# Last stage of a hybrid attention and mixture-of-experts layer: the two expert rows of a token are added on TensorE, and the scaling moves to ScalarE

### Which function is being tuned?

```python
out = jax.ops.segment_sum(ys * row_w[:, None], row_tok, num_segments=T)   # two expert rows for each token
h = layer_norm(ALPHA * h + ffn, ln3_g[l], ln3_b[l])                       # ffn is that out

def layer_norm(x, g, b):
    mu = jnp.mean(x, -1, keepdims=True)
    var = jnp.mean(jnp.square(x - mu), -1, keepdims=True)
    return (x - mu) * lax.rsqrt(var + LN_EPS) * g + b
```

### What was edited?

Four products with the identity matrix on TensorE add the two rows of each token in PSUM (psS, two buffers of 128x1024). DVE adds that sum to ALPHA times h in one instruction, takes the statistics, and then subtracts the mean and multiplies by the gain. ACT multiplies by the reciprocal deviation. POOL computes the power and adds the bias.

```diff
@@ gpsimd
-            for t in range(NT + 2):
+            for t in range(NT + 1):
                 if t < NT:
-                    pool.wait_ge(first_added, t + 1)
-                    nc.gpsimd.tensor_tensor(h2_at(t), h2_at(t), pair[t][:, 1, :], ALU.add).then_inc(both_added, 1)
-                if 0 <= t - 1 < NT:
-                    rsqrt_of_variance(("out", t - 1))
-                if t - 2 >= 0:
-                    pool.wait_ge(scaled, t - 1)
-                    nc.gpsimd.tensor_tensor(h2_at(t - 2), h2_at(t - 2), gb1[:, 1, :], ALU.add).then_inc(out_ready, 1)
+                    rsqrt_of_variance(("out", t))
+                if t:
+                    pool.wait_ge(scaled, t)
+                    nc.gpsimd.tensor_tensor(h2_at(t - 1), h2_at(t - 1), gb1[:, 1, :], ALU.add).then_inc(out_ready, 1)
@@ scalar
             nc.scalar.copy(psT[:, :, :], gb1[:, 0, :].rearrange("p (b n) -> p b n", b=2)).then_inc(g_in_psum, 1)
+            for t in range(NT):
+                n = LN_NO["out", t]
+                actq.wait_ge(centred, t + 1)
+                actq.wait_ge(rstd_ready, n + 1)
+                nc.scalar.activation(h2_at(t), h2_at(t), ACT.Copy, scale=rstd[:, n:n + 1]).then_inc(scaled, 1)
@@ vector
-            for t in range(NT + 2):
-                if t < NT:
-                    dve.wait_ge(ld_pair[t], 16)
-                    V.scalar_tensor_tensor(h2_at(t), h2_at(t), ALPHA, pair[t][:, 0, :], ALU.mult, ALU.add).then_inc(first_added, 1)
-                if 0 <= t - 1 < NT:
-                    n = LN_NO["out", t - 1]
-                    r = n % 2
-                    dve.wait_ge(both_added, t)
-                    V.bn_stats(stats[:, r, 0, :], h2_at(t - 1)[:, 0:512])
-                    settle(V.bn_stats(stats[:, r, 1, :], h2_at(t - 1)[:, 512:D]))
-                    settle(V.bn_aggr(mv[:, r, :], stats[:, r, :, :]))
-                    V.tensor_scalar(var[:, n:n + 1], mv[:, r, 1:2], LN_EPS, None, ALU.add).then_inc(var_ready, 1)
-                if t - 2 >= 0:
-                    n = LN_NO["out", t - 2]
-                    h = h2_at(t - 2)
-                    dve.wait_ge(rstd_ready, n + 1)
-                    settle(V.tensor_scalar(h, h, mv[:, n % 2, 0:1], rstd[:, n:n + 1], ALU.subtract, ALU.mult))
-                    V.tensor_tensor(h, h, g_psum, ALU.mult).then_inc(scaled, 1)
+            for t in range(NT):
+                n = LN_NO["out", t]
+                r, h = n % 2, h2_at(t)
+                dve.wait_ge(pair_summed, t + 1)
+                V.scalar_tensor_tensor(h, h, ALPHA, psS[:, t % 2, :], ALU.mult, ALU.add).then_inc(added, 1)
+                dve.wait_ge(added, t + 1)
+                V.bn_stats(stats[:, r, 0, :], h[:, 0:512])
+                settle(V.bn_stats(stats[:, r, 1, :], h[:, 512:D]))
+                settle(V.bn_aggr(mv[:, r, :], stats[:, r, :, :]))
+                V.tensor_scalar(var[:, n:n + 1], mv[:, r, 1:2], LN_EPS, None, ALU.add).then_inc(var_ready, 1)
+                V.scalar_tensor_tensor(h, h, mv[:, r, 0:1], g_psum, ALU.subtract, ALU.mult).then_inc(centred, 1)
@@ tensor, behind the item loop
+            for t in range(NT):
+                pe.wait_ge(ld_pair[t], 16)
+                if t >= 2:
+                    pe.wait_ge(added, t - 1)
+                elif t == 0:
+                    pe.wait_ge(rows_done, 1)
+                for c in range(2):
+                    for k in range(TOP_K):
+                        ins = mm(psS[:, t % 2, c * 512:(c + 1) * 512], ident[:, :], pair[t][:, k, c * 512:(c + 1) * 512], start=(k == 0), stop=(k == TOP_K - 1))
+                ins.then_inc(pair_summed, 1)
```

More of the change, by code:

```diff
@@ L316, in build_program @@
         ld_h2, st_out, g_in_psum, out_ready = sem("ld_h2"), sem("st_out"), sem("g_in_psum"), sem("out_ready")
-        first_added, both_added, scaled = sem("first_added"), sem("both_added"), sem("scaled")
+        pair_summed, added, centred, scaled = sem("pair_summed"), sem("added"), sem("centred"), sem("scaled")
         g_psum = psT[:, :, :].rearrange("p b n -> p (b n)")
```

### What did one profiled run look like?

One profiled execution on the slowest core, in us unless ns is written; L12 is line 12 of the kernel. 1 busy time (PEld: TensorE's weight loads), 2 busy tenths in 40 slices (PEclk: granted clock), 3 DMA queues, 4 the chain that ended last, 5 costly groups with the idle time before them and its releaser, 6 DMA issues.

```text
span 1614.1 us, 18070 instructions
## 1 busy us (share of the span) xinstructions
PE 1374.0 (85%) x6168; PEld 787.9 (49%) x6169; DVE 523.3 (32%) x1071; ACT 435.2 (27%) x833; POOL 196.7 (12%) x208
## 2 busy tenths in 40 slices
PE   1999998899999899999994799999998788989920
PEld 1545556667777656666663433334433233334400
DVE  3160036667766333333335211111111111111157
ACT  0112234444444201111120133332334334333100
POOL 1050000000000000000000111111111111110048
PEclk9999996799999999999996699999999999999965
DMA  9321020000003120000064589998899999997452
GB/s 337 100 89 53 0 51 1 1 1 2 1 1 92 59 111 13 27 27 27 27 232 146 184 340 391 366 360 312 330 363 358 405 379 381 364 403 297 155 241 91
DMA packets 88726, 287.18 MB, mean 178 GB/s; under 512 B 16192, under 2 KB 18624, under 8 KB 87648
## 3 DMA queue, kind: packets, MB, share of 16 engines
q1 hardware_dynamic: 74272, 266.94, 44.0%
q0 software_dynamic: 9504, 16.80, 2.8%
q10 hardware_dynamic: 4896, 2.71, 0.6%
HBM read 273.44 MB, written 29.88 MB: 188 GB/s over the span
## 4 chain that ended last, share of the span: by engine, by line
PE 74%; DMA 7%; DVE 7%; issue 3%; POOL 2%; ACTq 2%; ACT 2%; DVEq 1%; SPq 0%; POOLq 0%
PE psS L1493 18%; PE psS L1369 10%; PE psS L1507 9%; PE psS L1234 7%; DMA w_gu<-in_w_gate_up 7%; PE psT L1314 5%; PE psS L1286 4%; PE psM L1431 4%; PE psM L1333 2%; PE psS L1291 2%; PE psS L1274 2%; PE psT L1164 2%; PE psS L1183 1%; PE psS L1444 1%; PE psN L1418 1%
## 5 line engine op out<-in xcount | busy, mean ns | idle before, releaser
L1493 PE MATMUL psS<-w_gu,xgT 128*64 128x512 f32 (+1 forms) x1056 | 347.8, 612 | 18.3 <-DMA w_gu<-in_w_gate_up 16.1
L1493 PEld LDWEIGHTS psS<-w_gu,xgT 128*64 128x64 f32 (+1 forms) x1056 | 133.0, 165 | 211.2 <-issue 185.3
L1507 PE MATMUL psS<-w_dn,actT 128*64 128x512 f32 (+1 forms) x528 | 173.2, 599 | 0.8 <-ACT actT L804 0.8
L515 POOL TENSOR_TENSOR rstd<-var,neghalf 128x1 f32<-128x1 f32 x32 | 46.5, 1454 | 730.3 <-DVE var L829 730.3
L1314 PE MATMUL psT<-diag,prob 128*128 128x128 f32 (+1 forms) x816 | 114.9, 288 | 17.1 <-DVE diag L943 9.0
L1314 PEld LDWEIGHTS psT<-diag,prob 128*128 128x128 f32 (+1 forms) x816 | 103.4, 191 | 40.1 <-DVE diag L943 25.6
L1369 PE MATMUL psS<-w_o,yT 128*128 128x512 f32 x256 | 113.8, 600 | 3.7 <-DMA w_o<-in_w_o 3.7
L1507 PEld LDWEIGHTS psS<-w_dn,actT 128*64 128x64 f32 (+1 forms) x528 | 65.3, 162 | 104.4 <-issue 104.4
L1234 PE MATMUL psS<-hT,w_in_sb 128*128 128x512 f32 x256 | 112.4, 600 | 1.5 <-ACT hT L641 1.5
L1119 DVE TENSOR_SCALAR ye<-psS,tab_y 64x512 f32<-64x512 f32 x18 | 13.4, 743 | 291.2 <-PE psS L1507 291.2
L575 POOL DMA_INDIRECT expert_rows_scratch<-ye,tab_y x33 | 33.2, 1007 | 517.1 <-ACT xgT L786 236.3
(11 more groups left out here) (269 smaller groups left out, 1834.0 us busy)
## 6 DMA issues: line engine op xcount, KB each, us to landing
w_gu<-in_w_gate_up SPq DMA_DIRECT2D x64, 2048.0 KB, 18.7
w_dn<-in_w_down SPq DMA_DIRECT2D x33, 2048.0 KB, 12.1
h_scratch<-hring SPq DMA_DIRECT2D x16, 512.0 KB, 4.2
w_gu<-in_w_gate_up SPq DMA_DIRECT2D x2, 4096.0 KB, 19.8
pair<-expert_rows_scratch SPq DMA_DIRECT2D x8, 1024.0 KB, 11.8
hring<-in_x SPq DMA_DIRECT2D x8, 512.0 KB, 9.1
hring<-h_scratch SPq DMA_DIRECT2D x8, 512.0 KB, 3.3
w_in_sb<-in_w_in SPq DMA_DIRECT2D x1, 2560.0 KB, 25.3
```

The costliest lines, as they stand in the source:

```text
L515: nc.gpsimd.tensor_tensor(rstd[:, n:n + 1], var[:, n:n + 1], neghalf[:, 0:1], ALU.pow).then_inc(rstd_ready, 1)
L1493: ins = mm(out, x, w_gu[s][:, k, c * 512:(c + 1) * 512], start=(k == 0), stop=(k == KC - 1))
L1507: ins = mm(out, h, w_dn[s][:, k, c * 512:(c + 1) * 512], start=(k == 0), stop=(k == 3))
```

### What were the times without the change?

| what | value |
|---|---|
| median of 3 runs | 1615.35 us (1611.29 to 1618.72) |
| span of the profiled execution | 1614.1 us |
| last expert products (L1507) | start 1534.44, last 8.54 us |
| first load of pair issued (L499) | 1548.42 us |
| first instruction of the last stage (DVE L1136) | 1553.39 us |
| last instruction of the last stage (POOL L616) | start 1603.19, two in 5.14 us |
| copy of a 128x1024 tile on ACT (L807) | 1.02 us |
| the three POOL jobs of a tile in the chain (L611, L515, L616) | 2.76, 1.49 and 2.31 us |
| share of the chain from 1540 to 1614 us: POOL L611 on hring, L616 on h_first | 14.9%, 13.7% |

### What was expected?

TensorE's item loop was to delay the first sum to 1584.3 us, then DVE to set the pace: 3.4 first sum, 7 x 4.2 tiles, 4.2, 1.1, 2.3, 5.8 give 1630.7; with contention, over the median, 1632.4 us, range 1624 to 1639.

### Did it help?

Change in run time: +0.98%.

| kernel | median, us | lowest to highest | ratio to the kernel before (95% interval) |
|---|---|---|---|
| before | 1615.25 | 1611.29 to 1618.72 (4 runs) | |
| changed | 1629.64 | 1628.9 to 1632.8 (4 runs) | 1.0098 (1.0077 to 1.0119) |

The change costs 14.4 us, 0.98%; the interval of the ratio lies above 1, so the kernel is slower, by little. The profiled execution of the changed kernel has a span of 1627.3 us, that of the kernel before 1614.1 us.

What follows compares the result with a forecast made beforehand.

Steps and rivals of the forecast that it cites:

- the start of the sums waits for the item loop: TensorE steps through empty items until 1584.1 us, so the first sum begins about 1584.3; the first tile began at 1553.4 before.
- The way to the other side: TensorE reaches the sums when rows land, 1553.4 us, empty items costing less: about 1601.5 us; chance of faster 0.04.
- The rows' arrival: Before the last stage: rows of all tokens in SBUF some ten microseconds after the last products at about 1543 us.
- The first tile's sum: On TensorE after the item loop: four products take 3.4 us, so DVE starts at 1587.8 us.
- The clock part: First sum on TensorE: granted clock at 0.50 after the idle time, where 0.43 us a product was near full clock.
- The stage's own gain: Last stage: the pace goes from POOL's 6.56 us a tile to DVE's 4.2; eight tiles alone save some 18 us.
- The last tile's end: After the eighth tile is centred at 1621.5 us: scaling on ACT 1.1, bias 2.3, then 5.8 to the span's end.
- The store's end: End of the kernel: 5.8 us from the last bias' end to the span's end.
- The sum: Whole kernel: the steps end at 1630.7 us, 16.6 over the profile of before; taken as 17, giving 1632.4 us.
- contention: An allowance for a little contention, raising the forecast slowdown from 16.6 to 17 us.

### Why was the prediction right, and where a size was off?

**The main cause.** The kernel became 14.4 us slower because the first sum of two expert rows, placed on TensorE behind its loop over 48 items, could begin only when TensorE's sequencer had stepped through seven empty passes of 6.55 us each. The first tile's rows had been in SBUF for 30.55 us by then. With the empty passes skipped by one condition around the loop's body the changed kernel took 1600.39 us, 29.3 less than without it and 14.0 less than the kernel before. The same condition in the kernel before changed nothing, 1614.39 against 1614.37 us, as nothing stands behind the loop there.

**The step that carried the forecast: the start of the sums waits for the item loop.** It held, and it decided the sign. TensorE's sequencer was expected to leave its loop 41 us after the last product (1584.3 against 1543.0), and the first sum began 40.8 after it (1578.16 against 1537.4). With a loop of 22 passes in place of 24 the wait between the landed rows and the first sum fell from 30.55 to 17.34 us, by 13.2, so each pass counts in full as long as it ends after the load. All this was to be seen before the change in the starts of a branch that no wait and no busy time names: the row of the loop's own line had its last start at 1584.1 us, 41 us behind the last product.

**The way to the other side.** The prediction put 1601.5 us on the case that the sequencer reaches the sums by the time that the rows land, because the empty passes cost it less in the new program. They cost the same, 6.55 us against 6.6 before. When the condition made them short, 0.73 us each, the kernel took 1600.39 us, close to that price for a case that didn't come by itself.

**The rows' arrival.** The prediction had the rows of all tokens in SBUF some ten microseconds after the last product. Only those of the first tile were, 10.2 us after it (1547.6); the loads of the others kept the DMA engines busy until about 1565 us. That made no difference here, because the sums began at 1578.

**The first tile's sum was mis-sized.** It was put at 3.4 us, four products at half clock. It took 6.7 (1578.16 to 1584.90). Each of the float32 products is two matrix instructions in the trace (8 for a tile, 64 for eight tiles), and a row of 32 instructions had been read as 32 products. The clock part was right: after 41 us without work the first instructions ran at half, as the stretches of the changed kernel show (start and end, length, busy time of PE, PEld, DVE, ACT and POOL, granted clock, DMA share, GB/s):

```profile
1578.00:1581.00 3.00, 2.84 (x4) 1.32 (x5) 0.00 (x0) 0.00 (x0) 0.00 (x0) 0.50 0.00 0
1581.00:1584.00 3.00, 3.00 (x5) 1.20 (x4) 0.00 (x0) 0.00 (x0) 0.00 (x0) 0.50 0.00 0
1584.00:1590.00 6.00, 6.00 (x15) 2.66 (x14) 5.00 (x7) 0.91 (x1) 0.57 (x1) 1.00 0.00 0
```

0.50 is the level of 1.2 GHz and 1.00 that of 2.4. A tile's sum takes 8 x 0.43 = 3.4 us at the upper one, within the 4.07 us of a tile on DVE. At the lower one it would take 8 x 0.85 = 6.8 us, an estimate from the 0.85 us between the starts of the first weight loads (1579.14, 1580.00, 1580.85), and TensorE would have set the pace. It was at the lower level only until about 1584 us, within the first tile's sum. The Trainium skill states, in "FP8 and Floating Point Precision", section "TensorE Precision Notes", that true FP32 makes four passes through the array. The trace agrees: 2 x 0.43 us for 512 columns at 2.4 GHz is 4.0 cycles for a column.

**The stage's own gain: the tile from 6.56 to 4.2 us.** It held, and was forecast a little too small. DVE's tile took 4.07 us, seven of them 28.5 instead of 29.5. POOL's work in a tile fell further than expected, to 0.55 + 2.36 = 2.9 us where "about 4" was said, as the power takes 0.55 us when DVE doesn't hold it up, against 1.49 in the kernel before; but POOL no longer set the pace. The gain rests on the sum being in PSUM. Where DVE added both rows itself from SBUF, everything else as changed, the second addition took 1.23 us, the first stood still for 1.7 us beside POOL's bias addition, the tile took 7.04 us and the kernel 1617.2, no faster than the 1614.37 of the kernel before. The prediction had taken 1.23 us for that addition from a product with an operand in PSUM, and it came to 1.22.

**The last tile's end.** Scaling on ACT and bias on POOL were put at 3.4 us and took 4.05 (1617.57 to 1621.62), because the last bias addition stood in POOL's program behind the one before it. The store's end took 5.7 us, where 5.8 had been put.

**The sum.** From the last product to the end 1630.7 - 1543.0 = 87.7 us were forecast and 89.9 came. That is the net of, above all, a first tile's sum put 3.3 us too short, an end of the last tile 0.6 too short, seven tiles 1.0 too long and an end of the loop 0.5 too late. Two of the prediction's own steps were rounded up (1584.3 + 3.4 is 1587.7, and seven tiles of 4.2 are 29.4), 0.2 us together. The 0.4 us for contention, which lifted 16.6 to 17, rest on no row, and in the changed kernel DVE's addition took 1.21 or 1.22 us in all eight tiles. In the profile the last product ended 5.6 us earlier than in that of the kernel before, and 4.7 of this stood before the experts' first down product (930.6 against 935.3), behind an attention with a higher granted clock (0.90 against 0.79 from 250 to 350 us). The prediction had no such term. All together put the median of 1629.64 us inside the range of 1624 to 1639, 2.8 below the figure of 1632.4; so part of that closeness is luck, errors of opposite sign. Without the 5.6 us the time would have been about 1635, an estimate, still inside the range.

### What carries over to other kernels?

Work that is moved to an idle engine starts when that engine's sequencer gets there, not when its datapath is free. Before placing it behind a loop with a fixed count, look up the last start of the loop's closing branch in the trace. If it lies behind the data, skip the empty passes with one condition around the body, here worth 29 us for one line. Or place the work on an engine that has left its loop, as DVE had here; whether that gains depends on what the work costs there, and here it gained nothing (1617.2 us). And when POOL adds from SBUF at the same time, look at where DVE's operands lie. In this kernel an operand of DVE in PSUM was worth 1.7 us in a tile, 1.22 us instead of 2.93 beside a POOL addition, which is more than the 1.23 us of the second addition that it saved.

### What did the runs show of the hardware?

In the changed kernel's empty passes a skipped branch on TensorE's sequencer took 204 to 218 ns, and a load of one item's kind into a register 296 to 329 ns. Four such loads (1.2 us) and twelve skipped branches (2.5 us) are in a pass, and with the register operations between them it took 6.55 us. The Trainium skill gives about 108 ns for a compare-and-branch, in "Advanced Engine Details and Errata", section "Control Flow Timing". The trace differs, and the measurement decides: about 208 ns where the branch skipped its body, and 65 to 76 ns in the 33 passages of line 1521, whose body is run once for each item. The closing branch took 208 to 223 ns where the loop went on and 76 ns the last time.

A DVE addition with both tensor operands in SBUF stood still until POOL's addition had ended. In the kernel before, where DVE and POOL share the additions, both sides of this stand side by side (start, duration, engine, line, operation):

```profile
1569.48 2.80 POOL L611 TENSOR_TENSOR h_first<-h_first,pair 128x1024 f32<-128x1024 f32 x1
...
1571.24 2.11 DVE L1136 SCALAR_TENSOR_TENSOR hring<-hring,pair 128x1024 f32<-128x1024 f32 x1
1572.23 1.53 POOL L515 TENSOR_TENSOR rstd<-var,neghalf 128x1 f32<-128x1 f32 x1
```

POOL's addition ends at 1572.28 us and DVE's 1.07 later, at 1573.35; POOL's power, 0.55 us when it meets no such instruction, takes 1.53 and ends 0.41 after DVE's (1573.76). Where DVE added both rows in the otherwise changed kernel, its addition took 2.93 us beside POOL's against 1.23 alone and ended 1.08 after it: whenever it began, it ended the same time after POOL. The Trainium skill states, in "GPSIMD Engine Reference", section "Specifications", that POOL shares its SBUF interfaces with VectorE and that they contend where DVE has two SBUF inputs. The trace agrees, and with one operand in PSUM the same addition took 1.22 us beside POOL.

The granted clock between 250 and 350 us, in the attention, was 0.90 or 0.91 in the three profiled kernels with products behind the item loop (the changed one, with the condition, and with two passes fewer) and 0.79 in the three without, though the code of that stretch is the same. Whether that goes with the program or is chance is open, as each was profiled once, and the times of the runs lie too far apart within each kernel (1607.92 to 1621.9 us for the one before) to tell.
